# Two layers of experts: the place of the first expert's transposes, and four constant products ahead of the last down projection

## What was changed

The transposes of expert 0 move from behind expert 0's products to behind those of expert 1, and down(0) follows them directly. A new step `keep_on` makes PE multiply the identity by 256 columns of constants four times, into a bank that nobody reads, in front of the last down projection.

```diff
+    def keep_on(self, n):
+
+        self.add("keep_on", n=n, u=self.bank("pe"))
...
             if e + 1 < NE:
                 self.add("tokens_of", l=l, e=e + 1, fa=fa)
-            if e:
+            if e > 1:
                 self.down(l, e - 1)
...
-            self.add("turn_h", l=l, e=e, u=self.bank("dve"))
+            if e == 1:
+                self.add("turn_h", l=l, e=0, u=self.bank("dve"))
+                self.down(l, 0)
+            if e:
+                self.add("turn_h", l=l, e=e, u=self.bank("dve"))
             self.spread_out(1)
         self.pace = 1
+        self.keep_on(4)
         self.down(l, NE - 1)
...
+                elif s.kind == "keep_on":
+                    bank_free(u)
+                    for _ in range(s.n):
+                        last = mm(bank[u % 4][:, 0:256], ident, CST[:, 0:256], True, True)
+                    last.then_inc(*pe_done.inc(("bank", u)))
```

## The computation

```python
for g in range(N_GROUPS):          # 4 groups of 8 experts, D_EXPERT = 256
    hg = jax.nn.silu(jnp.einsum('nd,edf->nef', xt, w_g[g])) * jnp.einsum('nd,edf->nef', xt, w_u[g])
    y = y + jnp.einsum('nef,efd->nd', hg * comb[:, g, :, None].astype(hg.dtype), w_d[g])
...
x = layer_norm(ALPHA * x + ffn + ple, ln2_g[i], ln2_b[i])
```

## Where the time went without the edit

| | |
|---|---|
| median of 3 runs | 2035.6 us (2030.92 to 2040.48) |
| profiled execution: its own time | 2033.11 us |
| profiled execution: span | 2031.3 us |
| granted clock, mean of the span | 0.973 |
| PE, DVE, ACT busy | 94%, 70%, 53% of the span |
| 300 to 330 us: PE busy, DMA share, GB/s | 30.00 of 30 us, 1.02, 422 |
| 510 to 530 us: PE busy, DMA share, GB/s | 20.00 of 20 us, 0.73, 291 |

### One profiled run, no edit

One profiled execution on the slowest core, in us unless ns is written; L12 is line 12 of the kernel. 1 busy time (PEld: TensorE's weight loads), 2 busy tenths in 40 slices (PEclk: granted clock), 3 DMA queues, 4 the chain that ended last, 5 costly groups with the idle time before them and its releaser, 6 DMA issues.

```text
span 2031.3 us, 31158 instructions
## 1 busy us (share of the span) xinstructions
PE 1913.3 (94%) x12576; PEld 1750.0 (86%) x12576; DVE 1414.3 (70%) x2295; ACT 1076.6 (53%) x1686; POOL 88.5 (4%) x87
## 2 busy tenths in 40 slices
PE   7889989999889999999997899999998999999997
PEld 6779879999778898799896889998997889998997
DVE  5876778888668767898886666675445666675444
ACT  5454557777444545676773544444444645344443
POOL 2000010000010000100000000001001000001001
PEclk9999989999889999999998999999999999999999
DMA  7426169999444262799993343354554442454552
GB/s 288 145 84 235 48 261 408 389 408 420 167 166 146 104 229 71 296 414 374 422 421 121 130 154 137 125 187 148 190 191 170 157 160 105 146 184 148 187 189 82
DMA packets 60762, 426.77 MB, mean 210 GB/s; under 512 B 6928, under 2 KB 7056, under 8 KB 11584
## 3 DMA queue, kind: packets, MB, share of 16 engines
q1 hardware_dynamic: 59616, 421.65, 54.8%
q0 software_dynamic: 416, 1.81, 0.2%
q10 hardware_dynamic: 576, 1.19, 0.2%
HBM read 423.58 MB, written 1.05 MB: 209 GB/s over the span
## 4 chain that ended last, share of the span: by engine, by line
PE 78%; DVE 13%; ACT 4%; DMA 2%; issue 1%; POOL 1%; DVEq 0%; SPq 0%; ACTq 0%; POOLq 0%
PE bank L1041 63%; PE scp L1041 10%; DVE WSl L1384 4%; ACT WSh L1927 1%; PE bank L1135 1%; PE bank L1258 1%; ACT SC L1976 1%; DMA PT<-wts 1%; DMA ring<-wts 1%; PE bank L1120 1%; POOL sm L2163 1%; PE bank L1162 1%; DVE sm L1528 1%; DMA A<-wts 1%; PE bank L1278 1%
## 5 line engine op out<-in xcount | busy, mean ns | idle before, releaser
L1384 DVE TENSOR_TENSOR WSl<-ring,WSh 128x1024 fp32r<-128x1024 f32 (+3 forms) x512 | 591.2, 1198 | 213.9 <-ACT WSh L1927 212.2
L1927 ACT CAST WSh<-ring 128x1024 fp32r<-128x1024 f32 (+3 forms) x512 | 498.4, 1026 | 200.7 <-PE bank L1041 103.9
L1041 PE MATMUL bank<-XTh,WSh 128*128 128x256 f32 x1216 | 350.4, 288 | 7.2 <-DVE A L1563 4.4
L1041 PE MATMUL bank<-XTl,WSh 128*128 128x256 f32 x1216 | 346.6, 285 | 0.0
L1041 PE MATMUL bank<-XTh,WSl 128*128 128x256 f32 x1216 | 346.3, 285 | 0.0
L1041 PE MATMUL bank<-WSh,FA 128*128 128x512 f32 (+1 forms) x848 | 303.5, 391 | 3.9 <-DVE FA L1824 2.3
L1041 PE MATMUL bank<-WSl,FA 128*128 128x512 f32 (+1 forms) x680 | 264.0, 388 | 0.0
L1041 PEld LDWEIGHTS bank<-XTh,WSh 128*128 128x128 f32 x1216 | 236.1, 194 | 9.3 <-issue 5.5
L1041 PEld LDWEIGHTS bank<-XTl,WSh 128*128 128x128 f32 x1216 | 236.1, 194 | 0.2
L1041 PEld LDWEIGHTS bank<-XTh,WSl 128*128 128x128 f32 x1216 | 235.8, 194 | 0.0
L1041 PE MATMUL bank<-WSh,XTh 128*128 128x512 f32 (+4 forms) x544 | 205.3, 377 | 18.1 <-DVE WSl L1384 15.0
(11 more groups left out here) (279 smaller groups left out, 2939.4 us busy)
## 6 DMA issues: line engine op xcount, KB each, us to landing
ring<-wts SPq DMA_DIRECT2D x264, 1024.0 KB, 4.9
V<-wts SPq DMA_DIRECT2D x40, 1024.0 KB, 12.7
PT<-wts SPq DMA_DIRECT2D x30, 1024.0 KB, 9.7
H<-wts SPq DMA_DIRECT2D x28, 1024.0 KB, 9.3
GT<-wts SPq DMA_DIRECT2D x12, 1024.0 KB, 13.6
A<-wts SPq DMA_DIRECT2D x8, 1024.0 KB, 7.3
ring<-wts SPq DMA_DIRECT2D x8, 584.0 KB, 7.0
ring<-wts SPq DMA_DIRECT2D x4, 832.0 KB, 8.0
```

The source lines that it names most:

```text
L1041: return nc.tensor.matmul(dst, lhsT, rhs, start=start, stop=stop)
L1384: nc.vector.tensor_tensor(lo[:, c], buf[:, c], hi[:, c].bitcast(F32), ALU.subtract).then_inc(*lo_done.inc(("block", i)))
L1927: nc.scalar.copy(hi[:, c], buffers[s.buffer][:, c]).then_inc(*hi_done.inc(("half", i, k)))
```

## A guess before measuring

The prediction took PE to bound the expert loop, waiting at its two ends for short chains on ScalarE and VectorE. Head +11.4 us and tail -4.2 us gave +7.2 us, so 2042.8 us, range 2034.0 to 2052.0 us.

## Timing with the edit

The edit cost 0.51% of the run time.

| | before | after |
|---|---|---|
| median | 2034.78 us (8 runs, 2030.80 to 2040.48) | 2047.64 us (8 runs, 2043.16 to 2054.65) |
| ratio, with its 95% interval | | 1.0051 (1.0036 to 1.0066) |
| profiled execution: time, span | 2033.11, 2031.3 us | 2047.79, 2046.0 us |
| granted clock, mean of the span | 0.973 | 0.970 |

The kernel became slower by about 0.5%: 10.4 us by the ratio, 7.3 to 13.4 us by its interval. The medians themselves differ by 12.9 us, which lies in the interval.

A forecast was written before the change was run, and what follows sets the result against it.

The forecast's parts named there:

- Nothing is won by the transposes' place: Head of the expert loop: expert 1 can start at about 287.6 either way, so moving expert 0's transposes gains nothing.
- The wait in front of the first down projection: Head, each layer: down(0) starts at about 297.7 instead of 293.6, 4.1 us later, its fold behind expert 2's tokens.
- The clock behind that wait: Head, behind the new gap in front of down(0): a slowed clock adds 1.6 us a layer.
- The loop does not take it back: Expert loop behind the new gap: full of PE work, so the 4.1 us is not given back.
- The way to the other side: Expert loop: weight stream runs ahead in the gap, takes back 11.4 us, leaves the tail's gain, 2031.4 us; no chance given.
- The tail: Last down projection: four constant products fit the 1.87 us wait, it falls to 3.68 us, quicker transposes; -4.2 us in all.
- The sum: Both ends of the expert loop, two layers: 11.4 - 4.2 = +7.2 us, slower by 0.35%.
- within 0.5%: Whole kernel: the case that its time changes by no more than 0.5%, chance 0.63.
- slower: Whole kernel: the case that it becomes slower by over 0.5%, chance 0.32.

## Afterwards

### Why the kernel became slower, and how the prediction fared

**The main cause.** The kernel became slower by 10.4 us (7.3 to 13.4) because the change puts the first expert's down projection, down(0), directly behind the transposes from which its own input is made. TensorE then waits 3.41 us in each layer for the fold, the tanh and two products on VectorE and ScalarE, and works behind that wait at half clock for part of the next 9 us. From expert 0 to the last down projection this costs 7.05 us in one layer and 8.09 us in the other, 15.1 us together. The constant products at the other end of the loop give 5.7 us back. With the reordering alone the kernel took 1.0074 of before (1.0054 to 1.0093); with the constant products alone 0.9966 (0.9954 to 0.9978); with the whole change, but the first down projection moved one expert later, 0.9968 (0.9955 to 0.9980); with the whole change and seven more constant products in the wait, 1.0016 (1.0001 to 1.0031).

**Nothing is won by the transposes' place: right.** The prediction said that expert 1's products cannot start sooner, as their tokens come last. The time from expert 0's second block to expert 1's first product is 6.15 us in both traces. The transposes had stood in a wait that is there anyway.

**The wait in front of the first down projection: right, also in size.** It was said to start 4.1 us later; it starts 4.01 us behind the start of its transposes, which now stand where down(0) itself stood before, directly behind expert 1's products. The reason that was given, the fold standing behind the next tokens on VectorE, holds for a part: with the fold put ahead of the tokens, the wait fell from 3.41 to 2.34 us in the first layer and to 2.99 us in the second, in one run. The rest is the chain itself, 1.83 us from the fold's start to the down projection, and the time until VectorE is through with a weight split that stands ahead of the fold in both orders; that split ended later in the second layer.

**The clock behind that wait: this term was mis-sized.** The prediction added 1.6 us a layer, the surplus of the last down projection behind a wait of 1.87 us. Measured in the first layer, down(0) took 307.18 - 301.96 = 5.22 us to the next start instead of 3.52, the transposes 0.36 us more, and expert 2's products 1.21 us more (4.99 instead of 3.78), together 3.3 us. In the second layer the same sum is 3.3 + 0.4 + 0.7 = 4.4 us: the granted clock was 0.50 through the whole down projection, which took 7.06 us. With seven constant products put into the wait the down projection took 3.76 us at a clock of 1.00, and the way from it to the next down projection became 7.5 us shorter in two layers, while it started no sooner (4.03 and 4.42 us behind its transposes). So of the head's 15.1 us about half, 7.7 us, was the clock behind this wait, and not the 3.2 us of 11.4 that were forecast. In the second layer expert 1's products also ran 1.2 us slower than before (6.56 against 5.37 us to the next row). They took 6.56 us as well in the kernel with the constant products alone, whose head is that of before, so this part is not shown to come from the change. The step that failed was to take the surplus of one down projection, at one place, as the whole price of the slow clock behind any wait.

**The loop does not take it back: nearly right.** The way to the other side that the prediction named was that the loop makes good the lost time. In the second layer the loop before had a single wait of 0.91 us behind late weights, and it is gone after the change. From expert 2's end on, the loop took back 1.4 us there, of which this wait is 0.9, and 0.4 us in the first layer; the rest of the loop is full of products. With the constant products alone that wait is gone too and the same stretch is as short (231.1 us, 232.5 before), though there is no gap in the head. So what the loop took back in the second layer is not shown to come from the gap.

**The tail: right in kind, too small.** The down projection fell from 5.27 and 5.91 to 3.76 us, as forecast to 0.1 us, and the constant products took 1.89 us and delayed nothing. That the forecast 1.84 us is so near is luck: it took the 32 records of a down projection for 32 products. They are 16 products of 64 columns with two records each, so its price by column would have given 3.68 us for the four, which would not have fitted into the wait. The trace shows a column of the small products to cost about twice as much. The transposes behind it were given 0.2 us a layer; from their start to the scatter it took 4.61 us instead of 5.45 and 5.81, so 0.8 and 1.2 us, since the clock stayed up for them too. In the first layer it did so in every kernel with the constant products. In the second the tail took 9.1 us in two such kernels and 10.0 to 10.1 us in the three with a further edit at the head, against 12.5 us before, so there a part of the gain is not sure. Tail: -5.7 us instead of -4.2.

**The sum.** Forecast +11.4 - 4.2 = +7.2 us; the traces give +15.1 - 5.7 = +9.4 us, the ratio +10.4 us (7.3 to 13.4). The two misses, 3.7 us too little at the head and 1.5 us too little gain at the tail, went opposite ways, so the sum came nearer than its terms by luck. The time of 2047.64 us lay in the range of 2034 to 2052 us, and the ratio on the line between "within 0.5%" and "slower", so that its interval (1.0036 to 1.0066) covers both.

### What to carry to other kernels

Where one engine is full, place a consumer by when its input is ready, not beside its producer: one step between the transposes and the product that uses them had hidden a chain of 1.8 us on two other engines and the work in front of it, and its loss cost 7 to 8 us a layer. Price a wait of TensorE as the wait plus what the clock loses behind it, and look at the whole stretch behind it, not at one instruction. If the wait cannot be taken away, constant products that fit into it can give back the clock's share: here they cost no time that shows (the heads stayed within 0.2 us with those at the tail alone). They are worth it only where the wait stays.

### What was unexpected of the hardware

- The length of a wait alone did not tell what the clock did. Behind 1.87 us the last down projection took 5.72 us (reordering alone), behind 2.34 us the first took 3.75 us, behind 2.99 us 6.19, and behind 3.41 us it took 5.43 us once and 7.06 us three times (the changed kernel and the reordering alone, two layers each).
- Behind the first wait of the head, expert 1's products began at half clock in one kernel (4.05 us of waiting, first product 0.80 us) and at full clock in another (3.96 us, 0.50 us), where the clock fell some way into them. Stages that no edit touches differed by several us between kernels, so single profiled spans could not be compared (the two main ones differ by 14.7 us, their touched stages by 9.4).
- Each fp32 product of the down projections and of the constants stands in the trace as two matmul records: a down projection of 16 products of 64 columns is "x32"; of 256 columns, four products are "x8" and 1.89 us, seven are "x14" and 3.19 us.
